# Mean squares of the tokens of passes 2 to 4 from a token-major copy of x, on ScalarE and GpSimd, instead of squares and a reduce over the blocks

## The chip, the cores and the metric

The kernel runs on the 8 cores of one Trainium2 chip, each with its own share of the work and no exchange between them. The time is device microseconds of the slowest core. The engines are named as in the profile: PE is TensorE (matmuls), PEld its weight loads, DVE is VectorE, ACT is ScalarE, POOL is GpSimd, SP is SyncE, which here only starts DMA transfers.

## The reference

One layer of a hybrid encoder for a prompt of 2048 tokens and a sample of 64 tokens, width 1024. The part that matters here is at its head: every token is normalised by its root mean square, then goes through one wide projection, and the scan branch (xBC, dt) needs the whole history of tokens.

```python
def rmsnorm(x, w):
    xf = x.astype(jnp.float32)
    y = xf * lax.rsqrt(jnp.mean(xf * xf, axis=-1, keepdims=True) + EPS)
    return (y * w.astype(jnp.float32)).astype(x.dtype)
...
    h = rmsnorm(x, norm_w)
    q, k, v, z_a, xbc, z_b, dt_raw, g_a, g_b = jnp.split(h @ w_in, split_points(SPLITS), axis=-1)
...
    xbc = causal_conv(xpad, conv_w, conv_b)
    xs, bm, cm = jnp.split(xbc, [D_SSD, D_SSD + N_GROUPS * D_STATE], axis=-1)
    y, h_last = ssd_scan(xs, dt, a, bm, cm, h0)
```

Around it stand a windowed attention branch, a gated merge and an output projection with a residual.

## The kernel before

Each core owns 256 prompt tokens and 8 sample tokens. It computes the scan state of all earlier tokens itself, by going over up to 1792 of them (padded with zeros on the first cores) in four passes: pass 1 has 4 tiles of 128 tokens and the core's own tokens, pass 2 has 3 tiles, pass 3 has 4, pass 4 has 3. x is kept feature-major: `[128 features, 8, tokens]`, so that it can be the moving operand of a matmul. Two buffers, "a" for passes 1 and 3 and "b" for passes 2 and 4, hold the blocks of a pass, two blocks for each.

Matmuls run in a fast fp32 form with split operands: each weight tile (128x1024, a 512 KB transfer) is split into a high part (ACT, `high_w`, L669) and a low part (DVE, `low_w`, L1084), each block likewise (`high_h`, L684; `low_h`, L1128), and `project` makes three matmuls for each of the eight k (L1581 to L1583). There are four weight slots, filled three tiles ahead.

The tiles of the passes stand in `CONV_ORDER`: B0, B1, x0 to x7 in each pass, and C0, C1 at the end of pass 1. Each tile is one step; its place within a pass is `PASS_STEP`, j. In a step, PE projects the tile, transposes the tile of two steps before (`turn`, L1749) and makes the state of three steps before (`make_state`, L1762). ACT copies the projection out of PSUM (L761), applies the last tap of the convolution (L775) and, for the tile before, Silu (L784 to L787). DVE applies the other three taps (`taps`, L1253), weighs the transposed x (L1267), adds the state (L1280, L1278) and makes a low part of weights. In pass 1 POOL keeps the ends of each tile for the outputs (`keep_tails`, L580 to L582) and DVE's taps wait for it. Every engine runs its own list, written out by hand as a loop over `CONV_ORDER`; semaphores join them.

In the steps of pass p the blocks of pass p+1 are normalised, in these places: `NEXT_SQUARE` j = 0, 1 (ACT squares the block, L678, 128x1552 or 128x2064; DVE sums over the eight k, `sum_squares`, L1096), `NEXT_MEAN` j = 2, 3 (one small PE matmul with a matrix of 1/D sums over partitions, L1606), `NEXT_ROOTS` j = 3 (ACT: Ln, Exp, L693 and L694), `NEXT_RSTD` j = 3, 4 (DVE: one Newton step, `refine`, L1102 to L1104), `NEXT_SCALE` j = 3, 4, 5 (DVE: eight products a block, L1119), `NEXT_HIGH` j = 5, 6 and `NEXT_LOW` j = 6, 7. ACT's Ln and Exp need another function table than Silu.

dt is a 16-wide projection of its own: `project_dt` (L1705, L1706) stands behind x6 of the pass before (`DT_BEHIND`). Behind it follow, at distances of steps set by `DT_FROM`, `DT_TABLES`, `DT_SUMS` and `DT_WEIGHTS`: PE turns it to token-major (`turn_dt`, L1717), DVE adds the bias (L1190), ACT takes Abs and Exp (L817, L818), DVE makes a logarithm in two stages of small operations (`dt_tables`, L1201 to L1219), PE sums them up (`cumulate`, L1726, L1727), DVE makes decays (`dt_decays`, L1229 to L1238), ACT takes their Exp (`decay_exps`, L824, L825), DVE weighs (L1245).

The blocks of passes 3 and 4 are loaded from POOL's DMA queue (`load_next_h`, L595) as soon as x7 of the pass two before is projected; all weights come on SP's queue.

Of the kernel before, what the change touches and what calls it, by code (L numbers as in the profile page):

```python
# [82 lines left out]
NCONST = C_EPS + 1  # L83
# [135 lines left out]
def build_program():  # L219
# [5 lines left out]
    x_t = dram("x_t", [D, XCOLS], "ExternalInput")  # L225
    w_tiles = dram("w_tiles", [NTILES, P, KT * P], "ExternalInput")
# [53 lines left out]
    column_sums, mean_sq = sb("column_sums", [P, 2, BLOCK_COLS]), sb("mean_sq", [P, 2, BLOCK_COLS])  # L280
    newton = sb("newton", [P, HO])
# [97 lines left out]
    head_mean, all_mean = consts[:, C_HEAD:C_HEAD + P], consts[:, C_MEAN:C_MEAN + P]  # L379
    group_mean, ones = consts[:, C_GROUP:C_GROUP + P], consts[:, C_ONES:C_ONES + P]  # L380
# [9 lines left out]
             "fill_ready warmed squared summed mean_made root_made rstd_made scaled h_hi_ready h_ready "  # L390
# [13 lines left out]
    dma_names = ("consts_in params_in rel_in w_dt_in cached_k_in cached_v_in state_s_in rel_out bias_in k_doubles "  # L404
# [63 lines left out]
    NEXT_SQUARE, NEXT_MEAN, NEXT_HIGH, NEXT_LOW = {0: 0, 1: 1}, {2: 0, 3: 1}, {5: 0, 6: 1}, {6: 0, 7: 1}  # L468
# [3 lines left out]
    NEXT_RSTD, NEXT_SCALE = {3: 0, 4: 1}, {3: (0, (0,)), 4: (0, (1,)), 5: (1, (0, 1))}  # L472

    def next_block(places, t):

        p, j = t[2], PASS_STEP[t]
        return PASS_BLOCKS[p + 1][places[j]] if p < PASSES and j in places else None

    with es, nc.Block() as block:
# [94 lines left out]
        def _(pool):  # L574
# [79 lines left out]
        def _(act):  # L654
# [32 lines left out]
            def root(b):  # L687
# [306 lines left out]
            for i, t in enumerate(CONV_ORDER):  # L994
# [17 lines left out]
                if p < PASSES and j == NEXT_ROOTS:  # L1012
# [1055 lines left out]
```

## Time and profile before

| | us |
|---|---|
| median of 3 runs | 688.21 |
| lowest, highest | 687.9, 700.51 |
| the profiled execution | 686.93 |
| its span, slowest core (core 3) | 685.4 |
| spans of the eight cores | 674.9 to 685.4 |
| mean granted PE clock, eight cores | 0.953 to 0.97 |

Times in rows are microseconds from the start of the span; one instruction's duration in groups is in ns. The granted clock is given as a share of 2.4 GHz: 1.00 is 2.4 GHz and 0.50 is 1.2 GHz. An engine's idle time is put down to what released it ("<-"). Busy PE time contains time at the lower clock.

### The profile page before, as it was taken

The page shows a single profiled execution, that of the slowest core. Times are in us where ns is not written, and L with a number is a line of the kernel's source. Part 1 is how long each engine was busy: PE and PEld are TensorE (multiplying, and loading weights), DVE is VectorE, ACT ScalarE, POOL GpSimd, SP SyncE. Part 2 cuts the span into 40 slices and gives each one's busy share as a digit, 9 for nine tenths or more (in the row PEclk, how much of TensorE's full clock was granted, in tenths as well). Part 3 has the DMA queues.
Part 4 walks back from the last instruction along what each step waited for, and adds up shares of the span by engine and source line. Part 5 has one row for each costly group of instructions (what it writes and reads, how often), then busy time and mean ns, then how long its engine had stood idle before and what let it go on. Part 6 is the DMA issues. An engine that isn't in the chain of part 4 may idle for free.

```text
span 685.4 us, 13138 instructions; the slowest of 8 cores (674.9 to 685.4 us)
## 1 busy us (share of the span) xinstructions
PE 623.9 (91%) x4508; PEld 594.3 (87%) x4508; DVE 467.7 (68%) x813; ACT 355.2 (52%) x627; POOL 40.6 (6%) x66
## 2 busy tenths in 40 slices
PE   6979786999899999887898999999997989998897
PEld 5878776889899999887798999999996979998897
DVE  4756998621886764898928897677779783547654
ACT  4535453852855445576437563665476443274431
POOL 0000000321000001000010000200011110100000
PEclk9998898999999999998899999999999999899999
DMA  8784354112111113422242221842443433348452
GB/s 229 183 153 160 107 160 120 62 63 62 61 33 63 33 62 106 145 94 68 87 120 98 58 68 62 206 137 93 124 125 92 125 117 100 93 132 288 138 180 97
DMA packets 32096, 77.14 MB, mean 113 GB/s; under 512 B 3536, under 2 KB 16000, under 8 KB 32032
## 3 DMA queue, kind: packets, MB, share of 16 engines
q1 hardware_dynamic: 30368, 69.93, 33.9%
q0 software_dynamic: 1664, 6.39, 3.6%
q8 instruction: 37, 0.61, 0.4%
q14 instruction: 27, 0.22, 0.1%
HBM read 71.98 MB, written 4.05 MB: 111 GB/s over the span
## 4 chain that ended last, share of the span: by engine, by line
PE 50%; DVE 18%; issue 10%; DMA 10%; ACT 9%; SPq 1%; DVEq 1%; ACTq 0%; POOL 0%; POOLq 0%
PE banks L1581 13%; PE banks L1582 13%; PE banks L1583 13%; DMA w_lo_f<-w_tiles 6%; DVE shared L1253 4%; DVE w_lo L1084 3%; DMA rel_dram<-shared 2%; PE banks L1762 2%; ACT w_hi L669 2%; DMA ho_hi_f<-x_t 2%; DVE hp_f L1119 2%; PE banks L1749 1%; PE banks L1705 1%; PE banks L1706 1%; ACT shared L775 1%
## 5 line engine op out<-in xcount | busy, mean ns | idle before, releaser
L1581 PE MATMUL banks<-hp,w_hi 128*128 128x258 f32 (+2 forms) x544 | 169.1, 311 | 3.7 <-DVE hp_f L1403 2.0
L1084 DVE TENSOR_TENSOR w_lo<-w_lo_f,w_hi 128x1024 fp32r<-128x1024 f32 x105 | 129.2, 1232 | 59.9 <-ACT w_hi L669 58.7
L669 ACT ACTIVATE w_hi<-w_lo_f 128x1024 fp32r<-128x1024 f32 x110 | 115.5, 1051 | 96.7 <-DMA w_lo_f<-w_tiles 96.5
L1582 PE MATMUL banks<-hp,w_hi 128*128 128x258 f32 (+2 forms) x544 | 165.3, 304 | 0.0
L1583 PE MATMUL banks<-hp,w_lo 128*128 128x258 f32 (+2 forms) x544 | 165.1, 303 | 0.0
L1253 DVE SCALAR_TENSOR_TENSOR shared<-shared,params_sb 128x385 f32<-128x385 f32 (+3 forms) x126 | 95.9, 761 | 89.6 <-POOL shared L582 49.3
L1581 PE MATMUL banks<-ho_hi,w_hi 128*128 128x264 f32 (+3 forms) x432 | 135.3, 313 | 4.2 <-DVE shared L1149 1.3
L1582 PE MATMUL banks<-ho_lo,w_hi 128*128 128x264 f32 (+3 forms) x432 | 130.2, 301 | 0.0
L1583 PE MATMUL banks<-ho_hi,w_lo 128*128 128x264 f32 (+3 forms) x432 | 130.1, 301 | 0.0
L1581 PEld LDWEIGHTS banks<-hp,w_hi 128*128 128x128 f32 x544 | 105.1, 193 | 4.5 <-issue 4.3
L1582 PEld LDWEIGHTS banks<-hp,w_hi 128*128 128x128 f32 x544 | 104.9, 193 | 0.1
L1583 PEld LDWEIGHTS banks<-hp,w_lo 128*128 128x128 f32 x544 | 104.6, 192 | 0.0
L1581 PEld LDWEIGHTS banks<-ho_hi,w_hi 128*128 128x128 f32 x432 | 85.8, 199 | 8.7 <-issue 8.2
L1582 PEld LDWEIGHTS banks<-ho_lo,w_hi 128*128 128x128 f32 x432 | 85.9, 199 | 0.9 <-issue 0.5
L1583 PEld LDWEIGHTS banks<-ho_hi,w_lo 128*128 128x128 f32 x432 | 85.3, 197 | 0.0
L761 ACT ACTIVATE shared<-banks 128x258 f32<-128x258 f32 (+3 forms) x72 | 29.9, 418 | 73.7 <-PE banks L1583 73.4
L1581 PE MATMUL banks<-at_hi,w_hi 128*128 128x264 f32 x128 | 39.5, 309 | 2.9 <-DVE shared L1418 1.8
L775 ACT ACTIVATE shared<-shared,params_sb 128x385 f32<-128x385 f32 (+3 forms) x42 | 34.6, 824 | 8.4 <-ACT shared L761 7.4
L1582 PE MATMUL banks<-at_lo,w_hi 128*128 128x264 f32 x128 | 38.6, 301 | 0.0
L1583 PE MATMUL banks<-at_hi,w_lo 128*128 128x264 f32 x128 | 38.3, 300 | 0.0
L787 ACT ACTIVATE shared<-shared 128x512 f32<-128x512 f32 (+1 forms) x40 | 22.9, 573 | 23.5 <-DVE shared L1253 23.4
L1762 PE MATMUL banks<-shared 128*128 128x128 f32 x224 | 31.2, 280 | 1.3 <-DVE shared L1267 1.3
(224 smaller groups left out, 897.0 us busy)
## 6 DMA issues: line engine op xcount, KB each, us to landing
w_lo_f<-w_tiles SPq DMA_DIRECT2D x110, 512.0 KB, 3.6
hp_f<-x_t SPq DMA_DIRECT2D x2, 1032.0 KB, 12.8
hp_f<-x_t POOLq DMA_DIRECT2D x2, 1032.0 KB, 10.1
hp_f<-acs_dram POOLq DMA_DIRECT2D x2, 1024.0 KB, 13.1
hp_f<-x_t SPq DMA_DIRECT2D x2, 776.0 KB, 6.7
hp_f<-x_t POOLq DMA_DIRECT2D x2, 776.0 KB, 9.5
rel_dram<-shared SPq DMA_DIRECT2D x2, 656.0 KB, 11.6
shared<-x_t SPq DMA_DIRECT2D x1, 1056.0 KB, 9.9
```

The lines of the kernel that those rows point to most:

```text
L669: act.activation(w_hi[:, i % SLOTS, :, :], w_raw[:, i % SLOTS, :, :], ACT.Copy).then_inc(S["w_hi_ready"], 1)
L761: act.activation(pre[:, slot, at:at + n], bank_of(s)[:, 0:n], ACT.Copy).then_inc(S["act_emptied"], 1)
L775: act.activation(acc[:, i % 3, H0:at], pre[:, slot, H0:at], ACT.Identity, bias=conv_wb[:, c, TAPS:TAPS + 1], scale=conv_wb[:, c, H0:TAPS]) ...
L787: last = act.activation(acc[:, i % 3, LEAD:PASS_COLS[p]], acc[:, i % 3, LEAD:PASS_COLS[p]], ACT.Silu)
L1084: dve.tensor_tensor(w_lo[:, i % SLOTS, :, :], w_raw[:, i % SLOTS, :, :], w_hi[:, i % SLOTS, :, :].bitcast(FP32), ALU.subtract).then_inc(S[ ...
L1119: last = dve.scalar_tensor_tensor(h[:, k, :], x[:, k, :], params[:, A_NORM + k:A_NORM + k + 1], mean_place(b)[1], ALU.mult, ALU.mult)
L1253: ins = dve.scalar_tensor_tensor(acc[:, i % 3, H0:n], pre[:, slot, j:n - H0 + j], conv_wb[:, c, j:j + 1], acc[:, i % 3, H0:n], ALU.mult, A ...
L1581: pe.matmul(out, w_hi[:, w, k, :], hi[:, k, :], start=k == 0, stop=False)
L1582: pe.matmul(out, w_hi[:, w, k, :], lo[:, k, :], start=False, stop=False)
L1583: mm = pe.matmul(out, w_lo[:, w, k, :], hi[:, k, :], start=False, stop=k == KT - 1)
L1705: pe.matmul(bank_of(s)[0:2 * NH, 0:n], w_dt[:, k, :], hi[:, k, :], start=k == 0, stop=False)
L1762: mm = pe.matmul(banks[:, 5 + i % 2, 0:P], b_tok[:, p % 2, m, g * P:(g + 1) * P], xw[:, i % 2, m, :], start=m == 0, stop=m == PASS_TILES[p ...
```

## The change

The mean squares of the blocks of passes 2 to 4 are no longer made from the blocks. The host gives a second copy of those 1280 tokens of x, token-major, `x_rows`. In each of the first ten steps of pass 1 POOL loads one tile of 128 tokens (512 KB, one buffer) and ACT squares it in place with an accumulated sum for each partition, that is for each token. POOL makes the roots of four tiles in step 4 and of six tiles in step 11 (a power of -0.5 and most of a Newton step) and, for each pass, spreads them over a diagonal matrix in the memory of `column_sums`. A PE matmul with a matrix of ones in the place of the mean then gives each token's root on all partitions; ACT copies it to SBUF. The squares, sums and `rstd` steps of these blocks go. In pass 1 the later work on the blocks of pass 2 (mean, root copy, scale, high, low) stands three steps later than before, and the dt projection of pass 2 stands behind C1 instead of x6. In passes 2 and 3 it stands where it stood. Blocks of pass 1 and the core's own tokens are as before.

```diff
+TILE_OF = {p: PASS_START[p] // P for p in PASS_TILES}
+ROW_ORDER = ([TILE_OF[2] + m for m in range(PASS_TILES[2])] + [TILE_OF[2] - 1]
+             + [TILE_OF[3] + m for m in range(PASS_TILES[3] - 1)] + [TILE_OF[3] - 1]
+             + [TILE_OF[4] + m for m in range(PASS_TILES[4] - 1)])
...
 DT_BEHIND = {("x", KT - 2, _p - 1): _p for _p in range(2, PASSES + 1)} | {("zb", ZB_BEFORE + 1, 0): 1}
+DT_BEHIND = {("C", 1, 1) if p == 2 else t: p for t, p in DT_BEHIND.items()}
...
-    NEXT_SQUARE, NEXT_MEAN, NEXT_HIGH, NEXT_LOW = {0: 0, 1: 1}, {2: 0, 3: 1}, {5: 0, 6: 1}, {6: 0, 7: 1}
+    NEXT_MEAN, NEXT_HIGH, NEXT_LOW = {2: 0, 3: 1}, {5: 0, 6: 1}, {6: 0, 7: 1}
...
-    NEXT_RSTD, NEXT_SCALE = {3: 0, 4: 1}, {3: (0, (0,)), 4: (0, (1,)), 5: (1, (0, 1))}
+    NEXT_LATER = {p: 3 if p == 1 else 0 for p in PASS_TILES}
...
-        p, j = t[2], PASS_STEP[t]
+        p, j = t[2], PASS_STEP[t] - NEXT_LATER[t[2]]
...
+            def load_row(i):
+
+                if i < len(ROW_ORDER):
+                    if i:
+                        pool.wait_ge(S["rows_squared"], i)
+                    pool.dma_start(row_tile[:, :], x_rows_in[ROW_ORDER[i] * P:(ROW_ORDER[i] + 1) * P, :])\
+                        .then_inc(M["rows_in"], 16)
+
+            def row_roots(i, n):
+
+                total, mean, r, t = (row_stats[:, j, i:i + n] for j in range(4))
+                pool.wait_ge(S["rows_squared"], i + n)
+                own(pool.tensor_scalar(mean, total, 1.0 / D, EPS, ALU.mult, ALU.add))
+                own(pool.tensor_tensor(r, mean, minus_half[:, 0:n], ALU.pow))
+                own(pool.tensor_tensor(t, r, r, ALU.mult))
+                own(pool.tensor_tensor(t, t, mean, ALU.mult))
+                own(pool.tensor_scalar(t, t, 1.0, -3.0, ALU.mult, ALU.add))
+
+            def spread_root(at, columns, tile):
+
+                i, n = STAT_AT[tile], columns.shape[1]
+                return pool.tensor_scalar(spread[:, at:at + n], columns, row_stats[:, 3, i:i + 1],
+                                          row_stats[:, 2, i:i + 1], ALU.mult, ALU.mult)
...
             for t in CONV_ORDER:
                 if t in TAILED:
                     keep_tails(t)
+                if t[2] == 1:
+                    load_row(PASS_STEP[t] + 1)
+                    if PASS_STEP[t] == ROW_GROUPS[0]:
+                        row_roots(0, ROW_GROUPS[0])
+                        spread_pass(2)
+                    if t == ("C", 1, 1):
+                        row_roots(*ROW_GROUPS)
+                if 1 < t[2] < PASSES and PASS_STEP[t] == 0:
+                    spread_pass(t[2] + 1)
...
+            def square_row(i):
+                act.wait_ge(M["rows_in"], 16 * (i + 1))
+                act.activation(row_tile[:, :], row_tile[:, :], ACT.Square, accum_out=row_stats[:, 0, i:i + 1])\
+                    .then_inc(S["rows_squared"], 1)
...
+                if b >= PASS_BLOCKS[2][0]:
+                    act.activation(out, psum, ACT.Copy).then_inc(S["rstd_made"], 1)
+                    return
                 own(act.activation(out, psum, ACT.Ln, bias=eps))
...
-                if next_block(NEXT_SQUARE, t):
-                    square(next_block(NEXT_SQUARE, t))
+                if p == 1 and j < len(ROW_ORDER):
+                    square_row(j)
...
-                if next_block(NEXT_SQUARE, t):
-                    sum_squares(next_block(NEXT_SQUARE, t))
-                if next_block(NEXT_RSTD, t):
-                    rstd(next_block(NEXT_RSTD, t))
...
+                    pe.wait_ge(S["spread_ready"], (b - PASS_BLOCKS[2][0]) // 2 + 1)
...
+                if b >= PASS_BLOCKS[2][0]:
+                    pe.matmul(mean_place(b)[0], ones, spread[:, c:c + n], start=True, stop=True).then_inc(S["mean_made"], 1)
+                    return
```

## Rows read from the trace of the kernel before

**Rows 1.** The page, busy time by engine (share of the span, instructions).

```profile
PE 623.9 (91%) x4508; PEld 594.3 (87%) x4508; DVE 467.7 (68%) x813; ACT 355.2 (52%) x627; POOL 40.6 (6%) x66
```

**Rows 2.** Windows: length, busy PE, PEld, DVE, ACT, POOL (instructions), clock, DMA share, GB/s.

```profile
156.00:265.00 109.00, 106.79 (x820) 105.01 (x821) 67.17 (x100) 53.12 (x94) 6.98 (x28) 1.00 0.16 50
265.00:346.00 81.00, 69.06 (x393) 64.84 (x392) 68.18 (x116) 49.01 (x71) 3.25 (x11) 0.89 0.32 104
346.00:420.00 74.00, 70.98 (x567) 70.15 (x566) 57.22 (x103) 42.68 (x66) 1.75 (x2) 0.98 0.28 86
```

**Rows 3.** Windows of 4 us in passes 2 and 3, where PE stood or was slow.

```profile
284.00:288.00 4.00, 3.71 (x14) 3.74 (x15) 3.58 (x9) 2.40 (x3) 0.00 (x0) 0.57 0.09 28
...
312.00:316.00 4.00, 0.20 (x2) 0.00 (x0) 3.15 (x7) 2.48 (x5) 0.00 (x0) 0.86 0.38 131
316.00:320.00 4.00, 3.62 (x15) 3.65 (x16) 3.78 (x9) 2.43 (x4) 0.00 (x0) 0.50 0.01 2
...
340.00:344.00 4.00, 4.00 (x21) 3.18 (x20) 3.00 (x5) 0.38 (x1) 0.00 (x0) 0.50 0.00 0
...
376.00:380.00 4.00, 3.96 (x19) 3.99 (x20) 4.00 (x4) 0.11 (x1) 0.00 (x0) 0.57 0.01 4
```

**Rows 4.** DVE timeline of passes 2, 3: start, duration, line, operation, shapes [idle before].

```profile
285.39 2.07 DVE L1253 SCALAR_TENSOR_TENSOR shared<-shared,params_sb 128x385 f32<-128x385 f32 x3
...
290.89 3.92 DVE L1096 TENSOR_REDUCE column_sums<-hp_f 128x258 f32<-128x2064 f32 x1
...
298.22 3.86 DVE L1096 TENSOR_REDUCE column_sums<-hp_f 128x258 f32<-128x2064 f32 x1
...
320.29 2.06 DVE L1253 SCALAR_TENSOR_TENSOR shared<-shared,params_sb 128x385 f32<-128x385 f32 x3
...
377.14 2.92 DVE L1096 TENSOR_REDUCE column_sums<-hp_f 128x194 f32<-128x1552 f32 x1
```

**Rows 5.** ACT timeline in step x1 of pass 2.

```profile
307.31 1.28 ACT L693 ACT_TABLE_LOAD   x1
...
310.49 1.28 ACT L787 ACT_TABLE_LOAD   x1
```

**Rows 6.** PE timeline and waits: cumulate in passes 1 and 3; longest wait in pass 2.

```profile
187.41 0.45 PE L1726 MATMUL banks<-tables,consts_sb 128*128 128x112 f32 x2 [1.44 <-DVE tables L1219]
PE banks L1749 <- ACT shared L787: 4.2, 1, 4.2
PE banks L1726 <- DVE tables L1219: 1.5, 1, 1.5
PE banks L1749 <- DVE shared L1267: 1.2, 1, 1.2
```

**Rows 7.** ACT timeline in pass 1: taps of the second and two late steps.

```profile
178.85 1.09 ACT L775 ACTIVATE shared<-shared,params_sb 128x841 f32<-128x841 f32 x1
...
239.99 1.09 ACT L775 ACTIVATE shared<-shared,params_sb 128x841 f32<-128x841 f32 x1 [0.20 <-ACT shared L761]
...
250.72 1.09 ACT L775 ACTIVATE shared<-shared,params_sb 128x841 f32<-128x841 f32 x1 [0.20 <-ACT shared L761]
```

**Rows 8.** Groups by line: busy, mean ns of one, idle before.

```profile
L669 ACT ACTIVATE w_hi<-w_lo_f 128x1024 fp32r<-128x1024 f32 x110 | 115.5, 1051 | 96.7 <-DMA w_lo_f<-w_tiles 96.5
L726 ACT ACTIVATION_READ_ACCUMULATOR shared<-shared 128x1 f32 (+1 forms) x40 | 7.5, 187 | 0.0
```

**Rows 9.** POOL: timeline rows, group by line; DMA issues (KB each, us to landing).

```profile
187.49 0.95 POOL L580 COPY tails<-shared 128x3 f32<-128x3 f32 x1 [7.00 <-ACT shared L775]
268.35 1.97 POOL L595 DMA_DIRECT2D hp_f<-x_t  x2 [2.53 <-issue]
L587 POOL TENSOR_TENSOR w_lo<-w_lo_f,w_hi 128x1024 fp32r<-128x1024 f32 x5 | 12.3, 2466 | 144.8 <-ACT w_hi L669 144.8
hp_f<-x_t POOLq DMA_DIRECT2D x2, 776.0 KB, 9.5
w_lo_f<-w_tiles SPq DMA_DIRECT2D x110, 512.0 KB, 3.6
```

More of the change, by code:

```diff
@@ L82 @@
 C_EPS = C_FIRST + 1
-NCONST = C_EPS + 1
+C_HALF = C_EPS + 1
+ROW_GROUPS = (4, 6)
+NCONST = C_HALF + max(ROW_GROUPS)
 A_NORM, A_QW, A_KW, A_CONV = 0, KT, KT + 1, KT + 2
@@ L606, in load_ssd_rows, with own, spread_pass @@
                 pool.dma_start(state_s, state_in).then_inc(M["state_s_in"], 16)
+            chain = [0]
+            def own(ins):
+                chain[0] += 1
+                ins.then_inc(S["pool_own"], 1)
+                pool.wait_ge(S["pool_own"], chain[0])
+            def load_row(i):
[16 more added lines that the diff above has]
+                                          row_stats[:, 2, i:i + 1], ALU.mult, ALU.mult)
+            def spread_pass(p):
+                pool.wait_ge(S["mean_made"], PASS_BLOCKS[p][0])
+                if TILE_OF[p]:
+                    spread_root(0, ident[:, P - LEAD:P], TILE_OF[p] - 1)
+                else:
+                    pool.memset(spread[:, 0:LEAD], 0.0)
+                for m in range(PASS_TILES[p]):
+                    last = spread_root(LEAD + m * P, ident, TILE_OF[p] + m)
+                last.then_inc(S["spread_ready"], 1)
             pool.memset(fill, 0.0).then_inc(S["fill_ready"], 1)
@@ L611, in _ @@
             pool.wait_ge(M["params_in"], 16)
+            pool.wait_ge(M["consts_in"], 16)
+            load_row(0)
             for t in CONV_ORDER:
@@ L1011, in _ @@
                     decay_exps(DT_WEIGHTS[i])
-                if p < PASSES and j == NEXT_ROOTS:
+                if p < PASSES and j == NEXT_ROOTS + NEXT_LATER[p]:
                     for b in PASS_BLOCKS[p + 1]:
@@ L1115, in scale @@
                 dve.wait_ge(S["rstd_made"], b + 1)
-                if b not in IN_PSUM:
+                if b >= PASS_BLOCKS[2][0]:
+                    dve.wait_ge(x_in[b], 16)
+                elif b not in IN_PSUM:
                     dve.wait_ge(S["summed"], summed(b))
@@ L1493, in _ @@
                 low_w(AT[t] + AHEAD)
-                if next_block(NEXT_SQUARE, t):
-                    sum_squares(next_block(NEXT_SQUARE, t))
-                if next_block(NEXT_RSTD, t):
-                    rstd(next_block(NEXT_RSTD, t))
-                if p < PASSES and j in NEXT_SCALE:
-                    block, halves = NEXT_SCALE[j]
+                if p < PASSES and j - NEXT_LATER[p] in NEXT_SCALE:
+                    block, halves = NEXT_SCALE[j - NEXT_LATER[p]]
                     for half in halves:
@@ L1595, in mean @@
                     return
-                pe.wait_ge(S["summed"], b + 1 - sum(other < b for other in IN_PSUM))
+                if b < PASS_BLOCKS[2][0]:
+                    pe.wait_ge(S["summed"], b + 1 - sum(other < b for other in IN_PSUM))
+                else:
+                    pe.wait_ge(S["spread_ready"], (b - PASS_BLOCKS[2][0]) // 2 + 1)
                 if b >= 2:
-                    pe.wait_ge(S["rstd_made"], b - 1)
+                    pe.wait_ge(S["rstd_made"], max(b - 1, PASS_BLOCKS[2][0] if b >= PASS_BLOCKS[2][0] else 0))
                 for p in range(2, PASSES + 1):
@@ L1994, in constants @@
     out[:, C_EPS] = EPS
+    out[:, C_HALF:C_HALF + max(ROW_GROUPS)] = -0.5
     out[:, C_FIRST] = NEG if core == 0 else 0.0
```

17 lines of the change are left out of this document (11 added, 6 removed).

## The prediction

> **What bounds the kernel now.** I read the page first. TensorE (PE) is busy 91% of the span [rows 1], so the gain can only lie in its idle and in time at a lower clock. The windows by stage then say where [rows 2]: in pass 1 (156 to 265 us) PE is busy 106.8 of 109 us at full clock; in pass 2 and the turn into it (265 to 346) only 69.1 of 81 us, at a mean clock of 0.89; in pass 3 (346 to 420) 71.0 of 74 at 0.98. Windows of 4 us show the pattern inside these stages [rows 3]: PE stands still (0.20 of 4 us at 312), and right behind the idle the granted clock is 0.50 to 0.57, the lower of the two levels (1.2 GHz instead of 2.4), for some 4 us, at 284, 316, 340 and 376. The VectorE (DVE) timeline says what PE waits for [rows 4]: in pass 2 six steps' taps start between 285.39 and 320.29 (at 294.73, 302.01, 306.07 and 313.70 the four between), and between the first three of them stand the two reduces of squares, 3.92 and 3.86 us, back to back with the taps. Pass 3 has two more, of 3.03 and 2.92 us. So pass 2 is set by DVE, pass 1 and most of pass 3 by PE. The third reading is ScalarE (ACT) in step x1 of pass 2 [rows 5]: a table load at 307.31 for the roots and another at 310.49 back to Silu; behind them is PE's longest wait of the stage, 4.2 us [rows 6].
>
> **The change part by part.**
> Removed in pass 1: two squares (ACT) and two reduces of about 3 us (DVE). PE does not wait for DVE between 188 and 268 us, so this is worth only what it frees before the first cumulate, where PE waits 1.44 us [rows 6]: the second step's taps started right behind a reduce, at 180.92, and could start as soon as ACT's tap (178.85, 1.09 long) and GpSimd's (POOL) copies of the tails are done (180.31, 0.18 long) [rows 7], about 0.4 us earlier; 0.2 more because a row's square is shorter than the 1.49 us square of a block. Term: 0.6 us.
> Added in pass 1: ten squares of 128x1024 on ACT, each about 1.05 (the copy of the same shape) and 0.19 (the read of the accumulator) = 1.24 us [rows 8]. A late step has 10.73 us (taps at 239.99 and 250.72 [rows 7]) and ACT is busy 53.1 of 109 us in pass 1 [rows 2]: covered. Uncovered it would be 1.24 a step. The other side is the wait for the row itself. There is one row buffer, so a loop runs over three engines: square, issue by POOL (1.97 us for two, so about 1.0), landing. The landing of 512 KB on POOL's queue is not in the trace. The same size and row layout on SP's queue lands in 3.6 us; POOL's own blocks, larger, in shorter pieces and in pairs, take 9.5 [rows 9]. The loop is thus 5.8 to 11.7 us against a step of 10.7. I take a landing of 5, nearest to the row with the same layout, so nothing; at the long end 1.0 a step over some 8 steps, 8 us. The Trainium skill (DMA: Bandwidth & Descriptors, Anatomy of one DMA) fits about 2.0 us and the bytes at 436 GB/s, by which the landing would be an estimate of 3.2 us; the sum stays the same by it.
> POOL also gets five small operations and four or five of 128x128 per pass. It has 0.18 us for a copy of three columns and 2.47 us for 1024 columns with two inputs [rows 9], so a 128-column operation costs 0.2 to 0.4 us and the batch in step 4, with a power whose price no row shows, some 2 to 5 us. The work behind it is the next tails, about 8 us away, and DVE's taps wait for those. In that cover I cost it at nothing; without it DVE's taps of one step come up to 5 us late, of which PE would feel about 2.
> The later places in pass 1 (mean, root, scale, high and low part three steps on) leave the amount of work as it was. But the dt projection of pass 2, 16 matmuls and 2.9 us, moves from behind x6 to behind C1, and with it the chain of small DVE operations behind it.
> The turn (steps C0, C1, B0 of pass 2), step after step with the durations that the same operations have in the timelines of before: x7's taps come 2.9 us earlier, at 263.0; DVE then does taps 3.5, weighing 0.6, low part of the weights 1.2, state 0.3, low part of the first block 1.8, and C0's taps start at about 270.2. C0 adds the second low part, so DVE is free at 275.9. PE has finished C1 by about 274 and waits 1.9 us there for this low part, which it needs for the dt projection (2.7), then B0 (4.0), ACT's copy and tap (1.5): B0's taps start at 284.2 instead of 285.39. Gain 1.2, if the clock holds over that wait.
> Pass 2, from B0's taps on. Removed: reduces 3.92 and 3.86, six refining operations on DVE (two groups of 1.4), ACT's roots (a Copy stays, so the load at 307.31 goes). Moved in: before, the chain of dt lay half in C0 and C1; now B0 has dt bias, the Exp with its table load (1.28) and the first tables; B1 the second tables; x0 the sums; x1 the decay Exp with its table load. Distance between taps, before and after: B0 to B1 9.3 and 8.3 (taps 2.1, bias 0.2, Exp with load 2.0, tables 2.6, the rest 1.4); B1 to x0 7.3 and 5.6; x0 to x1 4.1 and 5.4 to 6.7; x1 to x2 7.6 and 6.5 to 7.3 (ACT: high weights 1.0, copy 0.5, Exp with load 1.6, two copies 0.9, Silu with load 1.8, copy and tap 1.4); x2 to x3 6.6 and 5.4. New is a wait: PE needs the second tables (about 296.9) for its cumulate in x0 and is ready at 292.5. It stands 4.4 us, x1's projection is queued behind it, and at the lower clock that projection costs 1.5 to 2 us more; that is why two distances have an upper end. With the 1.2 of the turn the gain is 4.9 at the lower ends and 2.8 at the upper; I take 3.5. From x3 to the end of the pass DVE's work is what it was (about 6 us a step against PE's 4.9), so the 2.5 us wait before the dt projection of pass 3 and its slow clock stay.
> Pass 3: the dt chain stands where it stood; the reduces go. B1's taps move from 370.20 to about 367.3 and x0's from 380 to 374.4. PE's waits at 373 (1.2) and at the cumulate (1.5) [rows 6] go, the 0.57 clock at 376 with them: 1.2 + 1.5 + 0.3 (before the second mean) + 1.8 for 4 us at 0.57 = 4.8.
> Pass 4 and all behind it: nothing changes.
> **Sum:** 0.6 + 3.5 + 4.8 = 8.9 us. The profiled execution took 686.9 (span 685.4); the median of three is 688.2. Less 8.9: 678.0 for an execution like the profiled one, and 679.3 for the median. I say 679. The other cores have the same distances, so the slowest of them gains the same.
>
> **The rivals.**
> *The clock holds and the reduces count in full* (0.20). DVE drops 7.8 + 2.8 us from pass 2, and if PE gets past both waits in the turn at full clock the moved chain hides beside it. Then 0.6 + 10.6 + 4.8 = 16.0, 672. For it: pass 2 follows DVE; at 301 to 303 PE waited twice, and no window there was slow. Against it: the wait of 4.4 us.
> *The dt chain eats the gain in pass 2* (0.25). If the clock falls at the turn and again at the cumulate, B0's taps come 1.5 us later than before and pass 2 gains nothing: 0.6 + 4.8 = 5.4, 683, and 686 if it falls once more. For it: four drops already follow on idle like this [rows 3].
> *Row loads come late, slower than before* (0.08). Landing L gives a loop of L + 2.3; each us above the step of 10.7 delays ACT's evacuation and with it PE. From L = 8.4 on it costs; from 9.5 on it eats most of the gain over 8 steps; at L = 11.2 it takes 22.4 us and the kernel is slower by 2%, 702. For it: POOL's 9.5, and a POOL copy of 0.95 us beside DVE's work instead of 0.18 [rows 9]. Against it: DMA is busy only 0.16 of pass 1 [rows 2]. The Trainium skill (GPSIMD Engine Reference, Key points) says that POOL contends with DVE operations with two inputs in SBUF, as taps and low weights are; the 0.95 us row agrees.
> *Nothing comes of it* (0.05): the freed DVE time turns into waits for PE and ACT everywhere, 688.
> The forecast itself has 0.42, with a range of its own from 675 to 683.
>
> **How the numbers follow.** Faster by over 2% means below 674.4; about 2% is what a measurement of this kernel tells from no change. It holds the first rival and the lower edge of the forecast: 0.22. Slower by over 2% is the late row loads: 0.08. Within 2% is the rest: 0.70. The range from 670 to 689 takes in the fast rival, the dt rival and no change, and leaves out the late loads and the far edges.
>
> **What would show it.** Pass 1: ACT waiting for the row load under 1 us after the first steps, steps of 10.2 to 10.7 us, PE still busy 98%. Turn: a new PE wait of about 2 us for the low part before the dt projection. Pass 2: no reduces, first taps 5.4 to 8.3 us apart, a PE wait of 3 to 5 us for the dt tables at the cumulate, a low clock behind it, and the stage about 3 to 5 us shorter. Pass 3: no wait at its cumulate, clock 1.00, about 5 us shorter. Wrong would be steps over 11 us in pass 1 with ACT waiting for the row, POOL's roots holding up the tails, or a pass 2 as long as before.

## The result, and the profile after

| | before | after |
|---|---|---|
| median, same chip, 10 runs each (us) | 699.13 | 684.56 |
| after / before | | 0.9889, 95% interval 0.9849 to 0.9929 |
| the same kernel again, in a later set of runs: median (us) | 692.58 | 678.87 |
| after / before there | | 0.9817, 95% interval 0.9782 to 0.9852 |
| span of the profiled execution, slowest core | 685.4 | 682.6 |

The ratios leave out disturbed runs, in which the cores of one half of the chip had a lower clock; the medians hold them. The kernel is faster, by 1.1% in the one set and 1.8% in the other. The forecast was 1.3% (679 against 688.2 us). Its likeliest verdict, no measurable difference (0.70 for a change within 2%), was wrong: the change is within 2%, but it is measurable.

The busy line of the page and two of its rows of DMA issues, after. They are of the slowest core (core 2) and answer to [rows 1] and [rows 9].

```profile
PE 628.4 (92%) x4508; PEld 600.8 (88%) x4508; DVE 442.0 (65%) x789; ACT 351.8 (52%) x633; POOL 59.6 (9%) x99
...
w_lo_f<-w_tiles SPq DMA_DIRECT2D x110, 512.0 KB, 3.5
row_tile<-x_rows POOLq DMA_DIRECT2D x10, 512.0 KB, 3.9
```

DVE lost 25.7 us of work (467.7 to 442.0), POOL gained 19. A row tile lands in 3.9 us, nearly as fast as a weight tile on SP's queue.

The windows of the three stages, after: first the slowest core (core 2), then core 4. They answer to [rows 2]. The last columns are granted clock, DMA share, GB/s.

```profile
156.00:265.00 109.00, 109.00 (x796) 108.67 (x795) 50.28 (x78) 56.03 (x103) 18.18 (x47) 0.88 0.29 97
265.00:346.00 81.00, 70.27 (x429) 66.39 (x428) 61.08 (x116) 46.33 (x74) 11.43 (x22) 0.96 0.32 105
346.00:420.00 74.00, 71.52 (x588) 70.78 (x588) 54.97 (x103) 40.32 (x63) 3.84 (x6) 1.00 0.30 94
```

```profile
156.00:265.00 109.00, 107.39 (x829) 106.78 (x829) 57.98 (x92) 60.37 (x110) 19.29 (x52) 1.00 0.31 103
265.00:346.00 81.00, 67.65 (x412) 63.47 (x411) 59.91 (x109) 42.59 (x68) 8.69 (x16) 0.98 0.31 99
346.00:420.00 74.00, 74.00 (x613) 72.58 (x611) 54.01 (x101) 41.44 (x65) 3.85 (x6) 1.00 0.29 94
```

On core 4 pass 3 has no idle left at all: 74.00 of 74 us at clock 1.00. The mean clock of the stretch with pass 2 went from 0.89 on the slowest core before (core 3; core 4 had 0.94) to 0.96 on core 2 and 0.98 on core 4. The clock of 0.88 in pass 1 of core 2 is something else and comes last. Core 4, which is free of it, is the one to read below.

**Stage lengths.** Windows at fixed times cut steps in two. A better ruler is the distance between the first steps (B0) of two passes, taken from DVE's taps, in which the prediction reckoned, or from ACT's tap of the same step, in which the expectations further down are written. By ACT's tap most cores agree within 0.2 us in passes 1 and 3. In pass 2 they lie between 75.2 and 75.5 before (one at 76.7), and after in two groups, three cores at 70.5 and five at 71.1 to 71.2. Before, three cores needed 78.3 to 78.6 us for pass 3. Where such a length was looked into, the difference was a low clock behind a wait.

| us | pass 1, incl. C0, C1 | pass 2 | pass 3 | sum |
|---|---|---|---|---|
| before, DVE's taps (most cores) | 117.2 | 73.4 | 77.0 | 267.6 |
| after, DVE's taps (core 4) | 116.6 | 70.6 | 71.7 | 258.9 |
| before, ACT's tap (most cores) | 116.0 | 75.5 | 77.1 | 268.6 |
| after, ACT's tap (core 4) | 117.5 | 70.5 | 71.8 | 259.8 |
| forecast change | -1.8 | -2.3 | -4.8 | -8.9 |

Both rulers give about 8.7 us less in sum (some 0.6 less on the five cores of the other group), and they share it out differently between passes 1 and 2, because before DVE's taps for B0 came 2.9 us behind ACT's and now come 0.8 behind. Pass 4 is 49.9 us in both on most cores, up to the taps of its last tile. What lies ahead of pass 1 takes 167 to 177 us and what lies behind those last taps 185 to 198; together 356 to 370, different from core to core in one execution. That is where the spread of the total comes from. It is also why the two slowest cores above differ by 2.8 us only: on them the four passes gave 6.4 us and the rest took 3.6 more.

By the ratios the totals fell by some 7.6 us in the first set and 12.6 in the second, the passes by 8.7. What the rest of the kernel adds or takes away was not tested.

The DVE timeline of pass 2 after, core 4: first taps of six steps, B0 to x3. It answers to [rows 4].

```profile
285.28 2.07 DVE L1329 SCALAR_TENSOR_TENSOR shared<-shared,params_sb 128x385 f32<-128x385 f32 x3 [5.00 <-ACT shared L849]
...
294.00 2.08 DVE L1329 SCALAR_TENSOR_TENSOR shared<-shared,params_sb 128x385 f32<-128x385 f32 x3
...
299.43 2.08 DVE L1329 SCALAR_TENSOR_TENSOR shared<-shared,params_sb 128x385 f32<-128x385 f32 x3
...
307.06 2.07 DVE L1329 SCALAR_TENSOR_TENSOR shared<-shared,params_sb 128x385 f32<-128x385 f32 x3 [2.25 <-ACT shared L849]
...
313.62 2.07 DVE L1329 SCALAR_TENSOR_TENSOR shared<-shared,params_sb 128x385 f32<-128x385 f32 x3 [0.48 <-ACT shared L849]
...
318.80 2.06 DVE L1329 SCALAR_TENSOR_TENSOR shared<-shared,params_sb 128x385 f32<-128x385 f32 x3
```

No reduce stands between them. The distances are 8.7, 5.4, 7.6, 6.6 and 5.2 us. In three of these steps DVE now waits for ACT's tap, so it no longer sets the pace of the whole pass. Between B0 and x0 it still does, through the dt tables, as the next rows show.

PE's three waits in the turn and pass 2 of core 4 that matter, from its timeline, then the waits of 265 to 346 us in sum (times, longest). They answer to [rows 6].

```profile
276.41 0.34 PE L1783 MATMUL banks<-hp,w_dt 128*32 128x388 f32 x1 [1.71 <-DVE hp L1204]
...
298.52 0.39 PE L1804 MATMUL banks<-tables,consts_sb 128*128 128x48 f32 x2 [4.18 <-DVE tables L1295]
...
338.20 0.28 PE L1783 MATMUL banks<-hp,w_dt 128*32 128x258 f32 x1 [2.52 <-DVE hp L1204]
```

```profile
PE banks L1827 <- DVE shared L1343: 5.0, 5, 1.4
PE banks L1783 <- DVE hp L1204: 4.2, 2, 2.5
PE banks L1804 <- DVE tables L1295: 4.2, 1, 4.2
```

The first is the wait for the second low part before the dt projection of pass 2, the second the wait for the dt tables at the cumulate, new the one, 0.9 us before the other, and both forecast. The third stood there before. In 346 to 420 us core 4 has no wait.

Windows of 4 us of core 4, at the same places as [rows 3] and at the cumulate.

```profile
284.00:288.00 4.00, 4.00 (x27) 3.97 (x28) 1.98 (x4) 1.34 (x4) 0.00 (x0) 1.00 0.42 140
296.00:300.00 4.00, 1.48 (x7) 1.39 (x8) 3.26 (x11) 2.93 (x5) 0.00 (x0) 0.91 0.27 104
300.00:304.00 4.00, 4.00 (x17) 4.00 (x17) 3.05 (x12) 0.53 (x1) 0.00 (x0) 0.67 0.00 0
...
340.00:344.00 4.00, 4.00 (x31) 3.82 (x29) 1.61 (x3) 1.17 (x3) 0.00 (x0) 1.00 0.02 4
...
376.00:380.00 4.00, 4.00 (x35) 4.00 (x34) 2.60 (x4) 3.79 (x6) 0.00 (x0) 1.00 0.42 133
```

Of the four stretches at 0.50 to 0.57 in [rows 3], which are of core 3, none is left here. Core 4 before had three of them: it had 1.00 at 284, 0.57 at 316 and at 340, and 0.50 at 376. One new one, behind the 4.2 us wait, has a mean of 0.67, with 17 matmuls in 4 us, against 27 at 284.

POOL's batch of roots in step 4 of pass 1, core 4, from its timeline: the power, the spreads, and the next step's tail copies.

```profile
213.40 1.05 POOL L645 TENSOR_TENSOR row_stats<-row_stats,consts_sb 128x4 f32<-128x4 f32 x1
...
216.02 1.65 POOL L653 TENSOR_SCALAR column_sums<-consts_sb,row_stats 128x4 f32<-128x4 f32 x4 [0.24 <-POOL row_stats L648]
218.97 0.19 POOL L596 COPY tails<-shared 128x3 f32<-128x3 f32 x1 [1.31 <-ACT shared L849]
```

The batch runs from 212.18 to 217.7, and the tails start on time: POOL waits 1.31 us for ACT before them.

### The profile page after: what moved, and what is told of

The parts are those of the page before. It is cut to its first block, busy times and chain, and to the rows that moved or that the text cites. A ratio compares the mean times of both kernels' runs of the same rounds, so it can differ in the third digit from the quotient of the medians.

```text
span 682.6 us, 13142 instructions; the slowest of 8 cores (664.7 to 682.6 us)
## 1 busy us (share of the span) xinstructions
PE 628.4 (92%) x4508; PEld 600.8 (88%) x4508; DVE 442.0 (65%) x789; ACT 351.8 (52%) x633; POOL 59.6 (9%) x99
## 4 chain that ended last, share of the span: by engine, by line
PE 65%; DVE 13%; DMA 8%; issue 6%; ACT 6%; SPq 1%; DVEq 0%; POOL 0%; ACTq 0%; POOLq 0%
PE banks L1653 17%; PE banks L1654 16%; PE banks L1655 16%; DMA w_lo_f<-w_tiles 4%; DVE w_lo L1158 3%; PE banks L1840 3%; DVE shared L1329 2%; DMA rel_dram<-shared 2%; DMA ho_hi_f<-x_t 2%; PE banks L1827 2%; DVE hp_f L1195 2%; ACT w_hi L739 1%; DVE hp L1204 1%; PE banks L1783 1%; PE banks L1784 1%
## 5 line engine op out<-in xcount | busy, mean ns | idle before, releaser
L1653 PE MATMUL banks<-ho_hi,w_hi 128*128 128x264 f32 (+3 forms) x432 | 137.6, 318 | 2.8 <-DVE shared L1225 1.0
L1654 PE MATMUL banks<-ho_lo,w_hi 128*128 128x264 f32 (+3 forms) x432 | 132.4, 306 | 0.0
L1655 PE MATMUL banks<-ho_hi,w_lo 128*128 128x264 f32 (+3 forms) x432 | 132.4, 306 | 0.0
L1653 PEld LDWEIGHTS banks<-hp,w_hi 128*128 128x128 f32 x544 | 107.3, 197 | 4.6 <-issue 4.3
L1654 PEld LDWEIGHTS banks<-hp,w_hi 128*128 128x128 f32 x544 | 107.1, 197 | 0.1
L1655 PEld LDWEIGHTS banks<-hp,w_lo 128*128 128x128 f32 x544 | 106.8, 196 | 0.0
L1653 PEld LDWEIGHTS banks<-ho_hi,w_hi 128*128 128x128 f32 x432 | 88.8, 205 | 7.3 <-issue 6.8
L1654 PEld LDWEIGHTS banks<-ho_lo,w_hi 128*128 128x128 f32 x432 | 88.8, 206 | 0.9 <-issue 0.5
L1655 PEld LDWEIGHTS banks<-ho_hi,w_lo 128*128 128x128 f32 x432 | 88.4, 205 | 0.0
L1653 PE MATMUL banks<-at_hi,w_hi 128*128 128x264 f32 x128 | 38.0, 297 | 1.7 <-DVE shared L1494 1.6
```

The costliest lines, as they stand in the source:

```text
L1653: pe.matmul(out, w_hi[:, w, k, :], hi[:, k, :], start=k == 0, stop=False)
L1654: pe.matmul(out, w_hi[:, w, k, :], lo[:, k, :], start=False, stop=False)
L1655: mm = pe.matmul(out, w_lo[:, w, k, :], hi[:, k, :], start=False, stop=k == KT - 1)
```

## The experiments

Lengths of passes are by ACT's tap, as in the expectations, from one profiled execution of each kernel, and over the eight cores where two ends are given.

**1. Move only the dt projection.** The kernel before, with one line of the change:

```diff
+DT_BEHIND = {("C", 1, 1) if p == 2 else t: p for t, p in DT_BEHIND.items()}
```

> The kernel before, with one part of the change alone: the dt projection of pass 2, and the chain behind it, stands behind C1 instead of x6. Squares and reduces stay. Lengths are read between ACT's taps of the first steps of the passes (before: pass 1 116.0 us, pass 2 75.4, pass 3 77.1). Theory (the moved chain has a price of its own): DVE now has dt tables and a 3.9 us reduce in the same steps B0 and B1, PE waits for the second tables at the cumulate for 6 us or more instead of 1, and passes 1 and 2 together are 4 to 8 us longer; pass 3 stays at 77.1. Rival (moving the chain costs nothing, as its work is the same): passes 1 and 2 together within 1 us of before.

Measured: ratio to before 1.0007 (0.9977 to 1.0038). Pass 1 took 115.3 us, pass 2 79.4 to 79.8 on seven cores (before 116.0 and 75.5). PE's waits of core 4 from 265 to 350 us:

```profile
PE banks L1727 <- DVE tables L1220: 7.1, 1, 7.1
PE banks L1750 <- DVE shared L1268: 5.8, 5, 1.7
PE banks L1706 <- DVE hp L1129: 2.5, 1, 2.5
```

Passes 1 and 2 together are 3.4 us longer (194.9 against 191.5). The total does not show it: 3.4 us are 0.5%, more than the upper end of its interval. By the stages the move alone is a loss: with the reduces still there, the tables are 7.1 us late for the cumulate. In the changed kernel, without the reduces, that wait is 4.2 us.

**2 and 3. Take only the reduces out,** of pass 2, then of pass 3. The sum over the blocks is cut to one column, so the mean squares of the next pass are wrong:

```diff
+                m = 1 if b in PASS_BLOCKS[3] else n
-                dve.tensor_reduce(column_sums[:, b % 2, 0:n], worked(buffer, c, n, 1)...
+                dve.tensor_reduce(column_sums[:, b % 2, 0:m], worked(buffer, c, m, 1)...
```

> The kernel before, with the two reduces in pass 2 cut to one column each (the sums of squares for the blocks of pass 3 are left out, their squares and roots stay). Theory (the reduces lie on DVE's chain, which sets pass 2): pass 2 gets 5 to 8 us shorter than 75.4, more than the 4.4 that the changed kernel has there, since the dt chain is not moved; pass 3 stays at 77.1. Rival (ACT's table loads and PE's low clock set pass 2, and the reduces are hidden beside them): less than 2 us.

> The kernel before, with the two reduces in pass 3 cut to one column each (the sums of squares for the blocks of pass 4 are left out). Theory (the gain of pass 3 is the reduces, and the waits and the low clock behind them): pass 3 goes from 77.1 to between 71.9 and 73.0 us, PE waits nowhere in it for over 0.5 us; pass 2 stays at 75.4. Rival (part of the 5.2 us comes from the squares, the roots' table load and the refining on DVE): pass 3 stays above 74.

Measured, pass 2: ratio 0.9892 (0.9867 to 0.9917); the pass takes 71.7 us on five cores, 3.8 less, and 74.3 to 74.7 on three where the clock fell once more. Pass 3: ratio 0.9913 (0.9885 to 0.9941); that pass takes 73.0 on all cores, 4.1 less than the 77.1 of most cores before. PE's one wait from 350 to 425 us without pass 3's reduces, core 4 (1.5 and 1.2 us in [rows 6]):

```profile
PE banks L1727 <- DVE tables L1220: 0.5, 1, 0.5
```

So 7.8 us of DVE work in pass 2 are worth 3.8, and 6 us in pass 3 are worth 4.1. Pass 3 came as the theory had it; pass 2 fell between the theory and its rival. Ahead of x0's taps ACT now sets the pace: it works almost without a gap from 297.6 to 305.7 us, with two loads of a function table and a square of 1.92 us, and DVE waits for it (core 0, without pass 2's reduces):

```profile
305.78 2.07 DVE L1254 SCALAR_TENSOR_TENSOR shared<-shared,params_sb 128x385 f32<-128x385 f32 x3 [2.84 <-ACT shared L775]
```

The totals fell by 1.1% and 0.9%, some 7.5 and 6 us, by more than the pass; what the rest is was not tested.

Experiments 1 to 3 together give 3.4 - 3.8 - 4.1 = -4.5 us, about half of the changed kernel's -8.8 by ACT's tap. The other half is in what no run took out alone (the squares, the roots and their table load, the Newton steps) and in how the parts act together: the moved chain costs less once the reduces are gone, as the wait at the cumulate shows (7.1 and 4.2 us).

**4. Everything one step earlier.** The changed kernel, with roots, means, scaling and parts in pass 1 two steps later than before instead of three, and dt behind C0:

```diff
-DT_BEHIND = {("C", 1, 1) if p == 2 else t: p for t, p in DT_BEHIND.items()}
+DT_BEHIND = {("C", 0, 1) if p == 2 else t: p for t, p in DT_BEHIND.items()}
-    NEXT_LATER = {p: 3 if p == 1 else 0 for p in PASS_TILES}
+    NEXT_LATER = {p: 2 if p == 1 else 0 for p in PASS_TILES}
-                    if PASS_STEP[t] == ROW_GROUPS[0]:
+                    if PASS_STEP[t] == ROW_GROUPS[0] - 1:
```

> The changed kernel with the blocks of pass 2 normalised two steps later than before instead of three, the roots of the first four tiles in step 3, and the dt projection of pass 2 behind C0 instead of C1. Theory (the 4.2 us that PE waits for the dt tables in pass 2 are the price of the late chain): the wait falls under 1.5 us, x0 to x1 goes from 9.0-9.7 to 5-6 us, and passes 1 and 2 together are 2 to 4 us shorter than 188.5; in all 0.983 to 0.987 of before. Rival (PE then waits for the second low part before the dt projection behind C0 instead, and the clock falls there): the two passes stay at 188 us or more, 0.989.

Measured: ratio 0.9815 (0.9785 to 0.9845). Pass 1 takes 122.7 us, pass 2 65.5 to 68.0, pass 3 71.9: passes 1 and 2 together 188.1 to 188.8 on four cores and 189.7 to 190.8 on the others, against 188.0 to 188.7 on the six cores after whose clock was 1.00 in pass 1. PE's waits, core 4, 156 to 275 us and then 265 to 346:

```profile
PE banks L1682 <- POOL column_sums L653: 1.7, 1, 1.7
```

```profile
PE banks L1783 <- DVE hp L1204: 4.2, 2, 2.5
PE banks L1804 <- DVE tables L1295: 4.0, 1, 4.0
```

The waits move with the work and a new one comes, for POOL's spread. The total looked 0.7% better than the changed kernel's 0.9889, but the stages show no such gain, and the changed kernel itself, run again, gave the same figure:

> The changed kernel once more, beside the kernel before and the next three on one chip, so that the total of the version with other hand-overs can be laid beside it. Both theories: ratio to before 0.985 to 0.993; by the distances between the first steps' last taps pass 1 117.5 us, pass 2 70.5 to 71.2, pass 3 71.8 (the slowest pass 1 of a die with a granted clock below 1.00 can be 120.4).

Measured: 0.9817 (0.9782 to 0.9852), pass 1 117.5 on all cores, pass 2 70.5 to 73.4, pass 3 71.8 to 71.9. A ratio of whole kernels from another set of runs can thus differ by 0.7% for the same code, though the two intervals just touch, and versions have to be compared within one set or by stages.

**5. Later sums in pass 2.** Run beside it: cumulate, decays and weights of pass 2 one step later. The second mean of that pass and ACT's copy of the second root go one step later too, so the run changes more than the sums.

```diff
-DT_SUMS = {i + 2: p for i, p in DT_TABLES.items()}
-DT_WEIGHTS = {i + 3: p for i, p in DT_TABLES.items()}
+DT_SUMS = {i + 2 + (p == 2): p for i, p in DT_TABLES.items()}
+DT_WEIGHTS = {i + 3 + (p == 2): p for i, p in DT_TABLES.items()}
...
-                if p < PASSES and j == NEXT_ROOTS + NEXT_LATER[p]:
+                if p == 2 and j in (3, 4):
+                    root(PASS_BLOCKS[3][j - 3])
+                elif p != 2 and p < PASSES and j == NEXT_ROOTS + NEXT_LATER[p]:
...
-                if next_block(NEXT_MEAN, t):
-                    mean(next_block(NEXT_MEAN, t))
+                means = {2: 0, 4: 1} if p == 2 else NEXT_MEAN
+                if next_block(means, t):
+                    mean(next_block(means, t))
```

> The changed kernel with pass 2's cumulate, its decays, tables and weights one step later (C1's next step but one instead of x0), so that tables of the chain softplus-exp are ready when TensorE gets there; the second root of the next pass's rows stays where room is. Theory (what is left of pass 2's loss is the one wait of 4.2 us at the cumulate and the 6.1 us projection at the slow clock behind it): the longest wait at the cumulate falls from 4.2 to 1 us or less, the step from x0 to x1 from 9.0-9.7 to about 6 us, passes 1 and 2 together from 188.5 to 185-186.5, and the whole 2 to 3.5 us below the changed kernel run beside it (ratio between the two about 0.996). Rival (the wait only moves to the next consumer, the weights' or the decays'): passes 1 and 2 within 1 us of 188.5, with a new wait of 3 us or more at a later step, and the same total.

Measured: 0.9813 (0.9774 to 0.9852), 678.58 us against 678.87 beside it. Pass 2 takes 67.8 us on two cores and 69.5 to 69.6 on six; after it was 70.5 to 73.4. The step x0 to x1 takes 5.5 us instead of 9.0, so the wait and the slow projection behind it are gone, as the theory said. PE's waits of 265 to 346 us, core 4:

```profile
PE banks L1829 <- DVE shared L1345: 4.4, 5, 1.4
PE banks L1785 <- DVE hp L1206: 4.2, 2, 2.5
PE banks L1684 <- DVE tables L1316: 2.5, 1, 2.5
```

But 2.5 us of it came back as a wait for the decays at a later mean, and x2 to x3 grew from 4.4 to 8.4 or 8.7 us. Against the 70.6 us of five cores of the kernel beside it 2.8 us are won on two cores and 1.0 to 1.1 on six, and the total does not show it. The difference between the two groups is mostly the clock at the dt projection of pass 3, low on the six. The gain of 2 to 3.5 us is only partly there, and no version beats the changed kernel beyond doubt.

**6. Is the row work in pass 1 free?** Load and square cut to 16 columns, so that the sums of squares leave out the other 1008:

```diff
-                    pool.dma_start(row_tile[:, :], x_rows_in[ROW_ORDER[i] * P:(ROW_ORDER[i] + 1) * P, :])\
+                    pool.dma_start(row_tile[:, 0:16], x_rows_in[ROW_ORDER[i] * P:(ROW_ORDER[i] + 1) * P, 0:16])\
-                act.activation(row_tile[:, :], row_tile[:, :], ACT.Square, ...
+                act.activation(row_tile[:, 0:16], row_tile[:, 0:16], ACT.Square, ...
```

> The changed kernel with each row tile's load and its squares cut to 16 columns of 1024, so that the mean squares are wrong but every instruction, root, spread and wait stays. It leaves out 97% of the bytes and most of ScalarE's 1.0 us per step. Theory (loads and squares lie beside other work in pass 1): pass 1 117.5 us within 0.3 on the cores at clock 1.00, passes 2 and 3 unchanged, the total within 0.3% of the changed kernel's. Rival (the ten loads and squares are what pass 1 pays 1.5 us for): pass 1 back to 116.0 or less, and the total 1.5 us or more below.

Measured: 0.9858 (0.981 to 0.9907), 683.27 us. Pass 1 takes 116.7 us, 0.8 less, and all of that is in its first step (12.1 to 11.2); the other nine are the same to 0.1 us. Nine of ten loads and squares cost nothing, the first 0.8 us. The total is not lower; its interval overlaps that of the changed kernel beside it (0.9817). On five cores the dt projection of pass 3 ran at the low clock, and their pass 2 takes 73.1 to 74.3 us.

**7. How late may a row be?** Three, one and two additions of 128x1024 on POOL ahead of each load:

```diff
+                        for _ in range(3):
+                            own(pool.tensor_tensor(row_tile[:, :], row_tile[:, :], row_tile[:, :], ALU.add))
                     pool.dma_start(row_tile[:, :], x_rows_in[ROW_ORDER[i] * P:(ROW_ORDER[i] + 1) * P, :])\
```

> The changed kernel with three additions of 128x1024 on GpSimd ahead of each row tile's load, estimated at 2 to 2.5 us each, so that the landing comes some 7 us later. Theory of the late row rival (the square waits for the landing, ScalarE's later work behind it, the next tile's issue behind the square; the loop of issue 0.5, landing 3.9, square 1.2 and 7 of additions is 12.7 to 13.6 us against steps of 10.7): ScalarE shows waits at the square, the last of the ten steps take 12 to 14 us, and pass 1 grows by 10 to 25 us. Rival (ScalarE has slack, or the issue does not wait for the square, and the lateness is absorbed): pass 1 within 3 us of 117.5, with waits at the square that nobody waits behind.

> One addition of 128x1024 on GpSimd ahead of each row tile's load instead of three; with its hand-over about 2.6 us, so that a tile is there some 6.5 us after its issue instead of 3.9. Theory (only lateness beyond the step's room counts): issue to next square is 5.0 us or more in all of the ten steps but one (issue at 176.7, next square at 181.3 in the changed kernel), so one square is late by 2 to 2.5 us, the others wait for nothing, and pass 1 grows by 0 to 2 us from 117.5. Rival (every microsecond ahead of the loads is paid, a third of the 28 us that three additions cost): pass 1 grows by 8 to 10 us.

> Two additions of 128x1024 on GpSimd ahead of each row tile's load, about 4.6 us together, so that a tile is there some 8.5 us after its issue. Theory of the turning point (room of 8.4 to 8.9 us in steps of 10.7 us, less in the first, shorter steps): squares in the first three steps late by 2 to 4.5 us, those in the long steps by 1 us or less, and pass 1 grows by 3 to 9 us. Rival (linear): by 17 to 20 us. A third answer, growth under 1 us, would say that ScalarE absorbs the lateness and that three additions broke through at another place.

| additions | pass 1 (us) | total (us; one execution each, none: median of 6) |
|---|---|---|
| none | 117.5 | 678.87 |
| one | 121.6 on two cores, to 126.7 | 692.16 |
| two | 133.1 to 134.1 | 697.62 |
| three | 144.9 to 146.3 | 717.14 |

Squares in the timeline of ACT with one addition, core 4, that waited for the row:

```profile
184.16 1.06 ACT L745 ACTIVATE row_tile<-row_tile 128x1024 f32<-128x1024 f32 x1 [2.52 <-DMA row_tile<-x_rows]
...
192.75 1.06 ACT L745 ACTIVATE row_tile<-row_tile 128x1024 f32<-128x1024 f32 x1 [2.99 <-DMA row_tile<-x_rows]
...
212.83 1.06 ACT L745 ACTIVATE row_tile<-row_tile 128x1024 f32<-128x1024 f32 x1 [0.59 <-DMA row_tile<-x_rows]
```

PE's waits with three additions, core 1, 156 to 290 us:

```profile
PE banks L1684 <- POOL column_sums L655: 10.5, 1, 10.5
PE banks L1806 <- DVE tables L1297: 9.4, 1, 9.4
```

One addition (1.9 us and 0.6 to its issue) costs 4.1 us where the clock held, more than the theory's 0 to 2, less than the rival's 8 to 10. The second costs 12 more, the third another 12, so neither a turning point of 8.4 us nor a straight line fits the totals.

The squares do wait: in the changed kernel two of them stand only 6.45 us apart (174.49 and 180.94), and the loop of square (1.1), 0.6 from its end to POOL's next issue and landing (3.9 from there) is 5.6. The late steps of 10.7 us have room, the shortest early one has 0.8 us. The slowest landing of a row is 5.3 us, so in the changed kernel itself the second square waited 0.4 to 0.6 us on three of eight cores (0.3 on three in the second run). On those of them whose clock was 1.00 pass 1 took 117.5 us like everywhere.

But PE does not pay for these waits. It pays at two places, and the traces of both say that the additions did it by themselves. The first is the cumulate, here of core 4 in the changed kernel and with one addition:

```profile
187.28 0.45 PE L1804 MATMUL banks<-tables,consts_sb 128*128 128x112 f32 x2 [1.19 <-DVE tables L1295]
...
189.54 0.45 PE L1806 MATMUL banks<-tables,consts_sb 128*128 128x112 f32 x2 [2.85 <-DVE tables L1297]
```

It waits 1.66 us longer for the tables, and that is what one group of DVE's operations on the tables takes longer while POOL adds (the group in the changed kernel, the same group with one addition, where line numbers are two higher, and the addition):

```profile
184.18 1.03 DVE L1286 SCALAR_TENSOR_TENSOR tables<-tables 128x112 f32<-128x112 f32 x3
...
184.79 2.69 DVE L1288 SCALAR_TENSOR_TENSOR tables<-tables 128x112 f32<-128x112 f32 x3
...
185.46 1.89 POOL L638 TENSOR_TENSOR row_tile<-row_tile 128x1024 f32<-128x1024 f32 x1 [4.20 <-ACT row_tile L745]
```

DVE's taps ahead of it start on time (13.8 us behind ACT's first tap in both).

The second place is the mean, which waits 2.2 us for POOL's spreads. POOL's batch of roots stands behind the same step's addition and its hand-over, 2.5 us; the square ahead of it waited 0.59 us for its row, so at most that much of the 4.1 us is the late row's.

With three additions it is the same at the cumulate: the tails stand behind the additions on POOL, so DVE's taps start 3.3 us later, and two of its steps on the tables take 4.8 us longer, together the 8.1 by which PE's wait grew on core 4 (with two additions 1.6 and 3.4, and the wait grew by 5.0). Of the wait of 10.2 us at that core's mean 7.3 are the step's own additions and hand-over, and some 3 can be the row's. A third wait comes there between x7 and C0, 5.9 us for DVE's weighing.

So rows that came 2.5 to 3 us late for two squares cost PE at most 0.6 us. What experiment 7 prices is additions on POOL. How late a row may be was not measured apart from them; a delay that occupies neither POOL nor DVE would be needed.

## Why the prediction was right or wrong

**The verdict was wrong, and the step that failed is "about 2% is what a measurement of this kernel tells from no change".** The sum of 8.9 us is 1.3%. The interval of the ratio is 0.4% to either side in both sets, a third of that and a fifth of the 2%. The forecast, the fast rival and most of the dt rival (0.42, 0.20, 0.25) gain 5 us or more, so 'faster' should have had about 0.8. No row supported the 2%: of the three times of the kernel before, two lie 0.3 us apart, and only the third, 700.51, is 1.8% away. The argument about the kernel was nearly right, and the verdict did not follow from it. That the time itself, 679, lies between the 678.87 and 684.56 measured is in part luck: the passes gave the 8.7 us by terms that missed in both directions, and the totals moved by 7.6 and 12.6.

By terms, by DVE's taps of core 4 after and of most cores before:

- **Start of pass 1, 0.6:** 0.7, by luck. The first eight steps took 84.2 us before and 83.5 after. A first square of 0.8 us is inside that (experiment 6), where the prediction had nothing; without it the gain would be 1.5. The wait at the first cumulate, by which the gain was to come, fell by 0.25 us only (1.44 to 1.19). By ACT's tap the first four steps gave 1.3, and the sixth and seventh, 11.0 and 11.1 us instead of 10.7, took 0.6 back; what makes these longer was not tested.
- **Turn, 1.2:** mis-sized, 0. x7's taps come 2.8 us earlier (13.5 to 10.7), as forecast, but C0, C1 and B0 take 22.2 us instead of 19.4; the prediction had 21.2 (263.0 to 284.2). The wait for the second low part came (1.71 us, forecast 1.9) and the clock held. What was short is each piece behind it: the dt projection starts 0.5 later than reckoned (276.41), it and B0's projection take 7.3 us instead of 6.7, and ACT's copy and tap 1.6 instead of 1.5. In experiment 1 both low parts are made before the turn and dt stands at the same place, so it prices the low parts: C1 to B0 takes 8.4 us by ACT's tap there, 10.8 here.
- **Pass 2 behind B0, 2.3:** 2.7 (2.1 on the five cores of the other group), by a partly different way. The distances came as 8.7, 5.4, 7.6, 6.6, 5.2 against 8.3, 5.6, 5.4 to 6.7, 6.5 to 7.3, 5.4. The one that missed is x0 to x1: the wait at the cumulate was sized well (4.18 against 4.4), and x1's projection behind it took 6.1 us, in part at the low clock, so the distance is 7.6, on five cores 8.2 or 8.3. B0 to x3 therefore gave 1.4, below the 1.6 of the upper ends. The rest came where none was forecast: the dt projection of pass 3 ran at full clock on all eight cores, 3.95 us instead of 6.61 on core 3 before and 5.48 on core 4. That is no firm effect. The same code, run again, had it at the low clock on two of eight cores; so had six in experiment 5 and five in experiment 6. Which way the clock goes behind an idle of 2.5 us stays open.
- **Pass 3, 4.8:** 5.2 or 5.3. Experiment 3 shows 4.1 from the reduces alone; what gives the other 1.1 was not taken apart.
- **Rows, nothing:** nearly right. The landing was 3.9 us, against the 5 taken and the bounds of 3.6 and 9.5. By the Trainium skill (DMA: Bandwidth & Descriptors, Anatomy of one DMA) it would have been 3.2, an estimate; the trace is 0.7 above it.
- **POOL's batch, 2 to 5 us and hidden:** 5.5 us, hidden by 1.3.
- **"The other cores have the same distances":** not quite. Before, pass 3 took 77.1 us on five cores and 78.3 to 78.6 on three, and pass 2 was 1.1 to 1.5 us longer on core 3 than on the rest. The low clock did not fall in the same places on all (core 4 had 1.00 at 284 and 0.50 at 376).

The rivals: the fast one (16 us) is refuted by the cumulate's wait of 4.2 us and by experiment 2, where 7.8 us of reduces gave 3.8. The dt chain was a real loss of 3.4 us with the reduces in place (experiment 1), which the rest of the change more than outweighed. The late rows did not come. Their turning point, L = 8.4, was worked out from a late step of 10.7 us, a margin of 4.5 us; in the shortest early step a square has 0.8, and it waits there. What such a wait costs PE was at most 0.6 us at 2.5 us of lateness (experiment 7), so the price that the rival put on a late row is neither confirmed nor refuted.

## What to carry to other kernels

Before giving chances, work out how fine the measurement is from the spread of the runs and of the cores, and derive the verdict from the sum by it. Judge a loop over several engines against the shortest step that it runs in, not the usual one. When work is taken off an engine that sets the pace, look for the engine that takes over: here 7.8 us gave 3.8, as ACT was next. When an experiment delays something by giving an engine more work, look in the trace for what that work does by itself: here the additions held up DVE and POOL's own next steps, and the late row hardly mattered.

## What the runs showed of the hardware

The granted clock in pass 1 stood at a value between its two levels. In the profiled execution after, on cores 2 and 3 (windows of core 2):

```profile
168.00:176.00 8.00, 8.00 (x56) 8.00 (x55) 0.00 (x0) 1.92 (x3) 0.18 (x2) 0.81 0.10 23
...
208.00:216.00 8.00, 8.00 (x58) 8.00 (x57) 4.65 (x5) 7.26 (x14) 0.95 (x4) 0.81 0.34 120
...
224.00:232.00 8.00, 8.00 (x64) 7.99 (x63) 2.81 (x3) 4.27 (x7) 3.42 (x11) 1.00 0.27 94
```

It is 0.81 from 168 to 220 us while PE never stands still, unlike the falls to 0.50 behind an idle. Matmuls of 258 columns come 0.134 us apart instead of 0.12, and pass 1 takes 120.3 or 120.4 us instead of 117.5. With one addition it was cores 0 and 1 (0.81 from 156 to 260 us, 126.7 us against 121.6). It was a pair of neighbouring cores each time, and not in the second run of the same code. What sets it off was not tested.

POOL's power costs 1.05 us for four columns and 1.45 for six, in the batches of the changed kernel on core 4, where multiplications of that shape cost 0.2 to 0.4. Its issue of a row load took 0.53 us, half of the 1.0 reckoned from [rows 9].

DVE and POOL slow each other down. Beside POOL's additions of 128x1024 a DVE operation of 128x112 took 1.95 us instead of 0.22, and a group of three 2.69 instead of 1.03 (experiment 7, core 4). The other way round, POOL's copy of three columns took 1.15 and 1.68 us instead of 0.18 at 269.05 and 274.43 in the changed kernel, beside DVE's low parts.
